# Retention output turned by one transposing DMA per tile instead of by TensorE

**Profile.** How to read it: one execution, slowest core, us unless ns; L and a number is a source line. 1 busy time by engine, 2 the same in 40 slices (tenths; PEclk the granted TensorE clock), 3 DMA queues, 4 the chain that set the end, 5 groups by cost and what they waited for, 6 DMA issues and landing times.

```text
span 1882.8 us, 28039 instructions; the slowest of 8 cores (1880.2 to 1882.8 us)
## 1 busy us (share of the span) xinstructions
PE 1794.4 (95%) x9180; PEld 851.5 (45%) x9180; DVE 910.5 (48%) x1611; ACT 515.8 (27%) x954; POOL 629.7 (33%) x816
## 2 busy tenths in 40 slices
PE   4897888899999999999999999999999999999998
PEld 2443444444444444444444444444544444444443
DVE  3554444544435334247666665665773513314228
ACT  3355556421110110122222322223342011010113
POOL 4213444530000000036667667667882000000002
PEclk9998989999999999999999999999999999999999
DMA  9612001053121332212014014014015122221004
GB/s 242 102 18 34 1 1 35 12 87 54 28 46 23 62 62 34 45 23 40 2 23 71 4 23 73 1 23 68 9 32 85 29 40 45 34 45 23 1 1 179
DMA packets 23757, 82.99 MB, mean 44 GB/s; under 512 B 2880, under 2 KB 3136, under 8 KB 23616
## 3 DMA queue, kind: packets, MB, share of 16 engines
q0 software_dynamic: 16704, 60.82, 19.7%
q1 hardware_dynamic: 6624, 20.26, 3.4%
q10 hardware_dynamic: 288, 0.10, 0.0%
HBM read 133.60 MB, written 8.39 MB: 75 GB/s over the span
## 4 chain that ended last, share of the span: by engine, by line
PE 87%; issue 4%; ACT 3%; DVE 3%; POOL 2%; DMA 1%; ACTq 0%; DVEq 0%; SPq 0%; POOLq 0%
PE pm L550 81%; PE pm L555 2%; PE pm L731 1%; PE pm L726 1%; DMA h<-x 1%; DVE h L895 1%; PE pm L722 1%; ACT junk L840 1%; DVE arena L964 1%; ACT L811 0%; POOL arena L1192 0%; DVE hnT L926 0%; ACT junk L772 0%; PE pm L713 0%; POOL arena L1212 0%
## 5 line engine op out<-in xcount | busy, mean ns | idle before, releaser
L550 PE MATMUL pm<-hnT,wring 128*128 128x512 bf16 x3968 | 881.7, 382 | 12.0 <-DVE hnT L926 10.5
L550 PEld LDWEIGHTS pm<-hnT,wring 128*128 128x128 bf16 x3968 | 389.0, 98 | 479.9 <-issue 24.9
L550 PE MATMUL pm<-wring,arena 128*128 128x512 bf16 x2176 | 512.6, 389 | 25.2 <-ACT arena L847 23.6
L895 DVE TENSOR_TENSOR h<-pm,h 128x512 f32<-128x512 f32 x416 | 286.3, 690 | 233.5 <-PE pm L550 232.2
L550 PEld LDWEIGHTS pm<-wring,arena 128*128 128x128 bf16 x2176 | 215.5, 100 | 291.4 <-issue 50.3
L1031 DVE TENSOR_TENSOR arena<-pm,arena 128x512 bf16<-128x512 f32 x176 | 121.8, 692 | 455.4 <-PE pm L550 452.4
L854 ACT ACTIVATE arena<-pm 128x512 f32<-128x512 f32 x176 | 105.1, 597 | 721.4 <-PE pm L550 721.2
L550 PE MATMUL pm<-wring,hnT 128*128 128x512 bf16 x1280 | 302.1, 379 | 0.0
L1146 POOL DMA_DIRECT2D wring<-wtiles x116 | 64.8, 562 | 699.9 <-PE pm L550 670.6
L550 PEld LDWEIGHTS pm<-wring,hnT 128*128 128x128 bf16 x1280 | 121.5, 98 | 130.0
L772 ACT ACTIVATE junk<-h 128x1024 bf16<-128x1024 f32 x80 | 84.5, 1056 | 124.0 <-DVE h L895 109.4
(11 more groups left out here) (111 smaller groups left out, 1264.5 us busy)
## 6 DMA issues: line engine op xcount, KB each, us to landing
wring<-wtiles POOLq DMA_DIRECT2D x116, 512.0 KB, 7.6
h<-x SPq DMA_DIRECT2D x16, 512.0 KB, 21.9
out<-arena SPq DMA_DIRECT2D x16, 512.0 KB, 2.7
xn<-positions SPq DMA_DIRECT2D x4, 256.0 KB, 6.6
arena<-ret_norm_w SPq DMA_DIRECT2D x4, 256.0 KB, 5.3
arena<-norm_final_w SPq DMA_DIRECT2D x1, 512.0 KB, 4.0
smask<-c_smask SPq DMA_DIRECT2D x1, 256.0 KB, 21.2
arena<-hgrn_norm_w SPq DMA_DIRECT2D x1, 256.0 KB, 18.7
```

What stands on the lines that cost most here:

```text
L550: mm = eng.matmul(out, lhsT=lhs[i], rhs=rhs[i], start=i == 0, stop=i == n - 1)
L895: bk.release(eng.tensor_tensor(out=hs, in0=bk.of(*use)[:, :], in1=hs, op=ALU.add), *use)
```

**Timings so far.**

| what | value |
|---|---|
| time, median of 3 runs | 1887.6 us (1885.22 to 1887.89) |
| the profiled execution, its own time | 1884.35 us |
| its span on the slowest core | 1882.8 us |
| busy TensorE / VectorE / GpSimd / ScalarE | 95% / 48% / 33% / 27% of the span |
| chain that ended last | PE 87%, issue 4%, ACT 3%, DVE 3%, POOL 2%, DMA 1% |
| store of 512 KB to the output from SyncE, issue to landing | 2.7 us |

**Task.**

```python
def retention_mixer(q, k, v, g, pos, norm_w):
    ...
    o = (o_intra + o_inter.transpose(1, 0, 2, 3, 4)).reshape(Bn, S, RET_HEADS, RET_HEAD_V)
    mu = jnp.mean(o, axis=-1, keepdims=True)
    oc = o - mu
    y = oc * lax.rsqrt(jnp.mean(oc * oc, axis=-1, keepdims=True) + EPS)
    y = y * norm_w.astype(f32).reshape(RET_HEADS, RET_HEAD_V)
    y = y.reshape(Bn, S, RET_V_DIM) * jax.nn.silu(g.astype(f32))
    return y.astype(q.dtype)

# in the layer loop
q, k, v, g = jnp.split(hn @ odd_w_in[o], odd_pts, axis=-1)
mix = retention_mixer(q, k, v, g, positions, ret_norm_w[o]) @ odd_w_out[o]
h = h + mix
```

**Change tried.** SyncE issues one transposing DMA per tile, from `y_sb` to `yT`. It waits for GpSimd's product of the tile, and from the third tile on for the output projection that read the same `yT` buffer. The output projection waits for that DMA, and GpSimd, before it overwrites a `y_sb` buffer, waits for the DMA that read it. The step `ret_flip` goes from the program, with its four transposes and ScalarE's copy. The loads of the norm weights of heads 2 and 3 stand behind the DMAs of tiles 15 and 31 in SyncE's order, and the load of the final norm weights behind that of tile 63.

```diff
@@ program_steps
-        if n >= 2:
-            yield ("ret_flip", n - 2)
@@ tensor_program
-            elif s[0] == "ret_flip":
-                n = s[1]
-                pt = bk.take(pe, 6, "ry_flip", n)[:, 0:256].bitcast(BF16)
-                pe.wait_ge(ys_ok, ys_ok.at(n))
-                flip(pt, y_sb[n % 2], 4, ("ry_flip", n))
             elif s[0] == "ret_out":
                 _, n, half = s
                 hh = n // T
                 p = bk.take(pe, bank_ret(), "ret_out", n, half)
-                pe.wait_ge(*bk.freed("ry_flip", n))
+                pe.wait_ge(yt_in[n % 2], 16 * (n // 2 + 1))
@@ scalar_program
-            elif s[0] == "ret_flip":
-                n = s[1]
-                act.wait_ge(*bk.filled("ry_flip", n))
-                pt = bk.of("ry_flip", n)[:, 0:256].bitcast(BF16)
-                cp = eng.activation(out=yT[n % 2], in_=pt.rearrange("p (j c) -> p j c", j=4), func=AF.Copy, scale=1.0)
-                bk.release(cp, "ry_flip", n)
@@ pool_program
                 if n >= 2:
-                    pool.wait_ge(*bk.filled("ry_flip", n - 2))
+                    pool.wait_ge(yt_in[n % 2], 16 * (n // 2))
                 ys_ok.mark(eng.tensor_tensor(out=y_sb[n % 2], in0=y1, in1=gsb[n % 2], op=ALU.mult), n)
@@ sync_program
-        for hh in range(4):
-            if hh == 1:
-                sp.wait_ge(*bk.freed("down", 0, 3, T - 1, 1))
-            elif hh > 1:
-                sp.wait_ge(gs_ok, gs_ok.at((hh - 1) * T - 1))
-            rnw_in[hh % 2].mark(eng.dma_start(out=rnw[hh % 2], in_=dr["ret_norm_w"][:, hh * 512:(hh + 1) * 512].partition_broadcast(128)), by=16)
+        rnw_in[0].mark(eng.dma_start(out=rnw[0], in_=dr["ret_norm_w"][:, 0:512].partition_broadcast(128)), by=16)
+        sp.wait_ge(*bk.freed("down", 0, 3, T - 1, 1))
+        rnw_in[1].mark(eng.dma_start(out=rnw[1], in_=dr["ret_norm_w"][:, 512:1024].partition_broadcast(128)), by=16)
+        for n in range(NT):
+            sp.wait_ge(ys_ok, ys_ok.at(n))
+            if n >= 2:
+                sp.wait_ge(*bk.filled("ret_out", n - 2, 1))
+            yt_in[n % 2].mark(eng.dma_start_transpose(out=yT[n % 2], in_=y_sb[n % 2]), by=16)
+            if n in (T - 1, 2 * T - 1):
+                hh = n // T + 2
+                rnw_in[hh % 2].mark(eng.dma_start(out=rnw[hh % 2], in_=dr["ret_norm_w"][:, hh * 512:(hh + 1) * 512].partition_broadcast(128)), by=16)
```

More of the change, by code:

```diff
@@ L481, in emit @@
     rnw_in = [sig("rnw_in%d" % i) for i in range(2)]
+    yt_in = [sig("yt_in%d" % i) for i in range(2)]
     out_done = [sig("out_done%d" % i) for i in range(NOT)]
```

**Outcome.** Change in run time: +0.55%.

| | before | with the change |
|---|---|---|
| time, median | 1886.8 us (4 runs) | 1897.2 us (4 runs, 1894.9 to 1899.0) |
| ratio | 1 | 1.0055, 95% interval 1.0038 to 1.0073 |
| span of the cores in the profiled execution | 1880.2 to 1882.8 us | 1874.9 to 1895.5 us |

The change makes the kernel slower by 10.4 us. In the profiled execution the cores, which were within 2.6 us of each other, now lie up to 20.6 us apart, and some of them are faster than before.

A forecast was written before the change was run, and what follows sets the result against it. The prediction took TensorE to bound the retention stage: 1887.6 us, less 14 us for the transposes, plus 3 us for bursts and the stage's end, gives 1877 us, 8 times in 10 between 1870 and 1930 us.

The forecast's parts named there:

- TensorE is the bound of the stage: Retention stage: TensorE is busy 60.00 us of a 60 us window at clock 1.00, so work leaving its order shortens the stage.
- a tile gives back 0.22 us: Four transposes per tile start at 1011.72, the next projection at 1011.94; removing them gives 0.22 us, not the 0.39 us busy.
- the 14 forecast: Retention stage: the gain from taking the transposes out of TensorE's order over 64 tiles, 14 us.
- ScalarE's copies: Retention stage: the 64 copies leave ScalarE, busy only 16.80 us of the 60 us window, and are worth nothing.
- 4.6 to 6.2 us of room: Between gated product and output projection: 6.2 us at one tile, 4.6 us at the next; a 3 to 4 us transfer fits.
- I charge 3 us: Retention stage: 3 us added for few tiles meeting weight bursts and for the stage's end, with less work to cover latency.
- the rows of before: Nearest SyncE transfers: 256 KB norm load 5.9 us among 9.0 us weight loads, 512 KB store 2.7 us; 128 KB should lie between.
- The way to the other side: Every tile: transfer about 8 us, some 1.1 us more per tile, ending near 1945 us; slower overall was given 0.30.

**Why the prediction was wrong.**

The prediction said 1877 us with a range of 1870 to 1930 us, and a kernel faster by 10.6 us. It came out at 1897.2 us, 10.4 us slower than the 1886.8 us of before, inside the range but on the other side.

The main cause of the outcome: five of the 64 transposing DMAs, the last tile of each of the first three heads and the last two of the stage, came later than TensorE needed them (on the slowest core a sixth, tile 9, by 0.65 us). With these five turned by TensorE as before and the other 59 by DMA, the kernel took 1876.4 us, 20.8 us less than with all 64 by DMA. Four of the five meet a queue of four 512 KB weight loads on the same DMA engines, and with the weight loads of the stage cut to a thirty-second the changed kernel took 1875.2 us, while the same cut in the kernel before changed nothing (1886.8 us).

Point by point:

- TensorE is the bound of the stage, and a tile gives back 0.22 us, not the 0.39 us of its row. Right: in the undisturbed stretches each tile came 0.22 to 0.23 us sooner against before. With the weight loads cut, the stretch from the first tile to the last went from 521.5 us to 508.6 to 509.2 us on all eight cores, 12.3 to 12.9 us of the 14 forecast. The tiles gave back nothing beyond TensorE's 0.22 us, so ScalarE's copies were worth nothing there; at the last two tiles, though, TensorE had waited 0.84 us for each copy.
- A 128 KB transposing DMA takes 3 to 4 us alone and fits into 4.6 to 6.2 us of room. Right for a transfer alone, which was even quicker than that: the median transfer landed 2.3 us after its issue, and in the undisturbed middle of a head no tile waited for it. The Trainium skill, in "VectorE: DVE Perf Modes", section "The three transpose paths", gives a DMA transpose of one 128 x 128 bf16 tile 1309 ns and TensorE 390 ns. By an estimate from these figures of the Trainium skill, four blocks would take 5.2 and 1.6 us. Here four such blocks landed in 2.3 us by DMA, and four cost TensorE's order 0.22 us, so both were cheaper.
- "I charge 3 us for the few tiles that meet weight bursts and for the stage's end." This is the step that failed. The mechanism was named, and the size was off by a factor of seven: putting TensorE back at the three head changes alone gave some 12 us, and at the last two tiles some 9 us more, 20.8 us together. Two things were not worked out. First, how long the transfer takes inside a burst: the rows of before had a 256 KB load at 5.9 us among weight loads of 9.0 us, and the prediction took them as an upper bound. In the burst the transfer took up to 9.3 us on the slowest core. The trace of before could have told more, for the smaller of the two rooms, 4.6 us behind the product that ends at 1016.86, is that of tile 15, the last of its head. Its four weight loads, in that trace (core 3):

```profile
L1146 POOL DMA_DIRECT2D wring<-wtiles x4: 537/537/629, 1008.4 to 1010.1; - x4
DMA to landing us min/median/max: 9.2/12.6/15.6
```

They were under way until 1025.7 us, past the 1021.5 us at which that tile's projection was to start, and the 9.0 us of the row is a median over all 27 loads. After the change the room on the slowest core was 4.6 to 4.7 us at tiles 15, 31 and 47 and some 6.5 us in the middle of a head, so the tiles with little room are the ones that meet the burst.

The transposing DMAs move 544 packets each (34,816 more hardware-queue packets over 64 DMAs), all under 512 bytes, and the weight loads move 144 each; that many small packets taking turns with large ones is the likely reason, argued from these counts; no run separates it from what the transposing itself does. The Trainium skill, "DMA: Bandwidth & Descriptors", section "Issuing engines are not separate DMA queues", says that DMAs from different issuing engines run on the same 16 DMA engines and interleave. The runs agree: SyncE's transfer became late through GpSimd's loads, 9.3 us against 4.3 us at most when these were cut.

Second, what a wait costs beyond itself: TensorE came back from waits of 3.1 to 4.8 us at a granted clock of 0.50, that is 1.2 GHz, where before the change the whole stage ran at 1.00. On the slowest core the trace has 20.5 us at that level in and just behind the stage, in four stretches. TensorE worked in 16.1 us of them, which is some 8 us lost (an estimate, half of 16.1) beside the 20.2 us of waits. This closes the sum on that core: 20.2 + 8 of loss, less 14 from the transposes and 1.7 from the two waits for ScalarE's copies that TensorE had before at the last two tiles, is 12.5 us, and from the start of the stage on the trace is 15.16 - 3.02 = 12.1 us longer.
- The way to the other side was a transfer of 8 us in every tile, ending near 1945 us. The transfer did take that long, but only in a few tiles, so that rival had the right number in the wrong place. A burst of four loads comes once per head, and on the slowest core one tile per burst was late by more than 0.7 us. That 1897.2 us lies inside the range is luck: this rival is the only way to a slower kernel that the prediction names, and it did not occur.
- The metric is the slowest of eight cores. The profiled execution had a core 5.5 us faster than before and one 15.1 us slower; the prediction reasoned on one core.

That the norm weight load, which the change moved next to the late transfers, was to blame did not hold: moved to the middle of the head, the kernel took 1896.9 us. What remains: the kernel with five tiles by TensorE should give 59 x 0.225 = 13.3 us and gave about 10 us; a wait of 1.1 us on its slowest core and a stretch of 3.4 us at the lower clock, in half of the cores at the stage's end, are a part of the rest, and the other part is open.

**What to carry to other kernels.**

A transfer in place of an instruction is cheap where there is room for its latency, but that latency must be read where the DMA engines are full, not from its median: here 2.3 us alone became 9.3 us beside four queued loads, against 4.6 us of room in just those tiles. Look for where the other queue's loads come in bursts and where the stage runs out of work to cover a transfer, and either leave the old way there or spread the loads. With at most one load per tile in the stage in place of four at once, the same 64 transposing DMAs made the kernel 0.36% faster (1879.7 us), where with the bursts they made it 0.55% slower.

**What the runs showed of the hardware.**

The cores go in pairs. In the profiled execution of the changed kernel, and in that of the kernel with TensorE at the three head changes, one core of each of the pairs 0-1, 2-3, 4-5 and 6-7 issued its first burst of weight loads at a head change 1.9 to 6.5 us later than the other, each counted from its own core's first instruction, and was the slower one at the end. In the first 4 us of its burst it moved about half as much as its partner did in its own. Whether the two bursts overlap in time is not shown. The window of core 5 in the changed kernel (us, busy us of the engines, clock, DMA share, GB/s):

```profile
1007.20:1011.20 4.00, 4.00 (x24) 1.90 (x22) 3.37 (x8) 0.60 (x1) 3.98 (x7) 1.00 0.87 59
```

The window of its partner, core 4, in the same execution:

```profile
1004.20:1008.20 4.00, 4.00 (x24) 1.92 (x22) 3.34 (x8) 0.60 (x1) 3.98 (x7) 1.00 0.85 139
```

Core 5 then waited 4.7 us for tile 15, and core 4 waited 2.4 us. With the weight loads cut to a thirty-second, six of the eight cores were within 1.4 us of each other in the profiled execution, and the other two had come into the stage 2 to 5 us later than these. What the two cores of a pair share, and whether it is one core that slows the other, was not tried. It fits with this that before the change, where TensorE did not wait for transfers in this stage, the cores ended within 2.6 us of each other.
